# A decoder step on one core: split-weight slabs spaced 544 bytes apart, moving operands and PSUM columns taken from last to first

## The chip, the cores and the metric

The kernel runs on one core of one Trainium2 chip. The metric is device time in microseconds for one execution; lower is better. The kernel before took 2123.25 us (median of three runs, 2122.40 to 2123.27 us).

## What is computed

One inference step of a one-layer decoder for 264 tokens (256 of a prompt, 8 single samples), in fp32. The parts that make the work are products of a 2048-wide activation with large weight matrices:

```python
proj = rmsnorm(x) @ w_in                      # 2048 x 7168
x = x + concat(y_conv, y_ret) @ w_out         # 2048 x 2048; convolution and retention heads between
q = rmsnorm(x) @ w_q                          # 2048 x 2048, then top 16 of 128 x 128 product keys, 8 heads
hid = gelu(xn @ u_tab.T)                      # 16384 experts; the kernel computes all of them
x = x + (gate * hid) @ v_tab                  # gate is zero for experts that were not picked
y = rmsnorm(x) * g
```

The two expert tables are 16384 x 2048 each, and all of both pass through TensorE.

## The kernel before, in words

Tokens lie along the free dimension: an activation is kept as chunks of 128 channels by 264 tokens. Every weight matrix is cut into 128 x 128 blocks, eight of which make a half (`HALF = 8`); there are 688 halves of 512 KB. SyncE loads half after half into the four-slot ring `raw` (L533). ScalarE rounds each to the type fp32r in `whi` (`hi_half`, L634), VectorE subtracts to get the remainder `wlo` (`lo_half`, L1181), and TensorE uses both (`half`, L922 to L932). The activations are split in the same way, into `xhi`/`xlo`, `xghi`/`xglo` or `wexp_hi`/`wexp_lo`. For each of the eight blocks `c` of a half TensorE makes three matmuls into one PSUM bank (L929 to L931):

```python
nc.tensor.matmul(out, whi[:, s, c], mh[c], start=start and c == 0, stop=False)
nc.tensor.matmul(out, whi[:, s, c], ml[c], start=False, stop=False)
mm = nc.tensor.matmul(out, wlo[:, s, c], mh[c], start=False, stop=stop and c == HALF - 1)
```

The second operand is the stationary one (128 columns of 4 bytes, 512 bytes in each partition), the third the moving one (264 columns, 1056 bytes). A weight load and a matmul go out for each line. The halves thus hold 688 x 24 = 16512 matmuls of this form. Blocks of a half lie 512 bytes apart in `whi` and `wlo`, slots 4096 bytes apart; chunks of a moving operand lie 1056 bytes apart. [...]

Order and queues: SyncE waits for `lo_done` before it refills a slot; ScalarE waits for `raw_full` and, three halves back, `half_used`; VectorE for `hi_done`; TensorE for `lo_done` once per half. Between halves TensorE does the small work of the heads (L973 to L1013), sums over partitions (L961), key scores (L1057) and the routing batches with bf16 operands (L1102), for which VectorE builds `onehot1` and `gated1` (`batch_in`, L1768 and L1777). The buffer `pair` (L242) holds squares and normed chunks before the routing and again at the end. `route_mem` (L300) is a region out of which the routing's lists are carved; its size is `ROUTE` = 8448 elements.

Of the kernel before, what the change touches and what calls it, by code (L numbers as in the profile page):

```python
# [20 lines left out]
F32 = mybir.dt.float32  # L21
F32R = mybir.dt.float32r
U32 = mybir.dt.uint32
BF16 = mybir.dt.bfloat16
# [4 lines left out]
P = 128  # L29
D = 2048  # L30
NPROMPT, NSAMPLE = 256, 8
T = NPROMPT + NSAMPLE
# [9 lines left out]
HALF = 8  # L42
HCOLS = HALF * P
RING = 4
BANKS = 4

SQ_RING = 4

# [4 lines left out]
SPAN = 64  # L53
GB = 8
# [26 lines left out]
assert C_TAIL + (GROUPS - MIXED) * GROUP == TILES  # L81
assert W_CONV == BANKS * HEADS and W_CONV % (2 * BANKS) == 0
FREED_U0 = (T_HEADS + T_CONV) // BANKS
FREED_MAIN = FREED_U0 + LEAD * GROUP // BANKS
FREED_TAIL = FREED_MAIN + MIXED * OUTS_ROUND // BANKS
CONST_LOADS = 7
# [4 lines left out]

ROUTE_AT = 32
ROUTE = ((LEAD + 1) * GROUP - ROUTE_AT) * T
BATCH_AT = 31
LEAD_BATCHES, ROUND_BATCHES = {}, {}


def place_batches():
    n = 0
    for k in range(BATCH_AT, LEAD_TILES):  # L100
        many = min(1 + (k - BATCH_AT) % 2, BATCHES - n)
        LEAD_BATCHES[k] = tuple(range(n, n + many))
# [105 lines left out]
def build(nc, halves, xT, conv_state, ret_state, norm_mix, conv_w, gn_g, gn_b, norm_ffn, keysT, norm_fin,  # L208
          consts, out_yT, out_conv, out_pret, out_sret):
    with ExitStack() as ctx:  # L210
        def sb(name, shape, dt=F32, scope=ctx):
            return scope.enter_context(nc.sbuf_tensor(name, shape, dt))

        def sem(name):
            return ctx.enter_context(nc.semaphore(name))


        raw = sb("raw", [P, RING, HALF, P])
        whi = sb("whi", [P, RING, HALF, P], F32R)
        wlo = sb("wlo", [P, RING, HALF, P], F32R)  # L220

        xhi = sb("xhi", [P, CH, T], F32R)
        xlo = sb("xlo", [P, CH, T], F32R)
# [9 lines left out]
        i1T = sb("i1T", [P, T, 2], BF16)  # L233
# [3 lines left out]
        iota16 = sb("iota16", [P, NK], BF16)  # L237
        pair = sb("pair", [P, 2, T])
# [52 lines left out]
        hid = sb("hid", [P, (LEAD + 1) * GROUP, T])  # L291
        here = hid[:, LEAD_TILES:].rearrange("p a t -> p (a t)").rearrange("p (i b k t) -> p i b k t", i=2, b=BLOCKS, k=QUAD)
        scope = ExitStack()
        route_mem = sb("route_mem", [P, ROUTE], F32, scope)
        scope.close()
        wexp_hi = sb("wexp_hi", [P, GROUP, T], F32R)
        wexp_lo = sb("wexp_lo", [P, GROUP, T], F32R)


        onehot1 = sb("onehot1", [P, GB, SPAN], BF16)  # L300
        gated1 = sb("gated1", [P, 2, PARTS, GB, SPAN], BF16)
        onehot2 = sb("onehot2", [P, 2, GB, P], BF16)

# [8 lines left out]
        def carver(region):  # L312
            at = [0]

            def carve(*shape):
                n = int(np.prod(shape))
                at[0] += n
                assert at[0] <= ROUTE
                names = " ".join("abcd"[:len(shape)])
                return region[:, at[0] - n:at[0]].rearrange(f"p ({names}) -> p {names}",  # L320
                                                            **dict(zip("abcd", shape)))
            return carve
# [60 lines left out]
        half_used = sem("half_used")  # L383
        bank_free = [sem(f"bank_free{b}") for b in range(BANKS)]
        keep_in = sem("keep_in")
# [117 lines left out]
        def u_tile(g):  # L503
            return W_U0 if isinstance(g, int) and g == 0 else W_MAIN + (g - 1) * TILES_ROUND
# [6 lines left out]
        @block.sync  # L511
        def _(sp):
            def x_block(c):
                sp.dma_start(acc[:, 4 * c:4 * c + 4, :], xT[:, 4 * c:4 * c + 4, :]).then_inc(x_in[c], 16)

            def first_half(s):
                sp.dma_start(raw[:, s], halves[s]).then_inc(raw_full[s], 16)

            sp.dma_start(gains[:, 0, :], norm_mix).then_inc(gain_in, 16)
            x_block(0)  # L520
            first_half(0)
            x_block(1)
            x_block(2)
            first_half(1)
            x_block(3)
            first_half(2)
            sp.dma_start(keep[:], consts[:, 0:KEEP]).then_inc(keep_in, 16)
            first_half(3)

            def fetch(n, at):  # L530
                for s in range(RING):
                    sp.wait_ge(lo_done, n + s - (RING - 1))
                    sp.dma_start(raw[:, s], halves[at + s]).then_inc(raw_full[s], 16)  # L533

            turns = 2 * GROUP // RING
            with sp.Fori(1, 2 * (C_LEAD + GROUP) // RING) as r:
                fetch(r * RING, r * RING)
            with sp.Fori(1, LEAD) as g:
                for i in range(turns):
                    fetch(2 * (C_LEAD + g * GROUP) + i * RING, 2 * u_tile(g) + i * RING)  # L540
            with sp.Fori(0, MIXED) as g:
                n = 2 * (C_MAIN + g * TILES_ROUND)
                for i in range(turns):
                    fetch(n + i * RING, 2 * u_tile(g + LEAD) + i * RING)
                for i in range(turns):
                    fetch(n + 2 * GROUP + i * RING, 2 * v_tile(g) + i * RING)
            with sp.Fori(MIXED, GROUPS - 1) as g:
                for i in range(turns):
                    fetch(2 * (C_TAIL + (g - MIXED) * GROUP) + i * RING, 2 * v_tile(g) + i * RING)
            g = GROUPS - 1  # L550
            for i in range(turns):
                fetch(2 * (C_TAIL + (g - MIXED) * GROUP) + i * RING, 2 * v_tile(g) + i * RING)
            for b, (c, n) in enumerate(FINAL):
                sp.wait_ge(y_out, b + 1)
                sp.dma_start(out_yT[:, c:c + n, :], acc[:, c:c + n, :]).then_inc(stored, 16)
            sp.wait_ge(stored, len(FINAL) * 16)
            sp.wait_ge(conv_stored, 16)
            sp.wait_ge(st_stored, 32 * HEADS)
# [68 lines left out]
        def _(act):  # L627
# [8 lines left out]
            def ahead(r, k):  # L636

                hi_half(r, 2 * k + 2)
                hi_half(r, 2 * k + 3)
# [136 lines left out]
            r0 = W_CONV // 2  # L776
            ahead(r0, BANKS)
            head(HEADS + 1)
# [140 lines left out]

        @block.tensor  # L920
        def _(pe):
            def half(r, off, out, mh, ml, start, stop, waits=()):  # L922

                s = off % RING
                pe.wait_ge(lo_done, RING * r + off + 1)
                for c in range(HALF):
                    for sem_, need in (waits[c] if c in waits else ()):
                        pe.wait_ge(sem_, need)
                    nc.tensor.matmul(out, whi[:, s, c], mh[c], start=start and c == 0, stop=False)  # L929
                    nc.tensor.matmul(out, whi[:, s, c], ml[c], start=False, stop=False)  # L930
                    mm = nc.tensor.matmul(out, wlo[:, s, c], mh[c], start=False, stop=stop and c == HALF - 1)  # L931
                mm.then_inc(half_used, 1)  # L932

            def out_free(o4, off):
# [191 lines left out]
            for b, src in ((4, pick1), (5, pick2), (6, pgate)):  # L1126
                for t, (t0, n) in enumerate(TOK):
                    flat = src[:, t].rearrange("p h k -> p (h k)")
                    mm = nc.tensor.transpose(bank[b][:, t0:t0 + n], flat[0:n], ident[0:n, 0:n])
# [43 lines left out]
        def _(dve):  # L1173
            v = nc.vector
            ch = Chain(dve, dve_step)
# [340 lines left out]
            def pace():  # L1516

                n = paced[0]
                if n < 2 * (C_LEAD + BATCH_AT - 1) + 2:
                    lo_half(n // RING, n % RING)  # L1520
# [236 lines left out]
            def batch_in(n):  # L1757

                half, b, e = n // BATCHES, n % BATCHES, n % 2
                if n >= 2:  # L1760
                    dve.wait_ge(gb_used, n - 1)
                if n:
                    dve.wait_ge(gb_ready, n)

                def equal(out, ids, picks, k):

                    shape = [P, GB, k // 2, 2]
                    return v.tensor_tensor(out.rearrange("p t (a d) -> p t a d", d=2),  # L1768
                                           ids.rearrange("p (a d) -> p a d", d=2).unsqueeze(1).to_broadcast(shape),
                                           picks[:, tokens_of(b)].unsqueeze(2).to_broadcast(shape), ALU.is_equal)  # L1770

                ch.did(equal(onehot1[:], iota16[:, half * SPAN:(half + 1) * SPAN], i1T, SPAN))
                equal(onehot2[:, e], iota16[:], i2T, P)
                ch.wait()
                shape = [P, GB, SPAN // 2, 2]
                for part in range(PARTS):
                    last = v.tensor_tensor(gated1[:, e, part].rearrange("p t (a d) -> p t a d", d=2),  # L1777
                                           onehot1[:].rearrange("p t (a d) -> p t a d", d=2),
                                           gate_parts[:, part, tokens_of(b)].unsqueeze(2).to_broadcast(shape),
                                           ALU.mult)  # L1780
                last.then_inc(gb_ready, 1)
# [4 lines left out]

            while paced[0] < 2 * (C_LEAD + BATCH_AT - 1) + 2:
                pace()
            for n in range(BATCH_AT - 1, LEAD_TILES):
                ahead(C_LEAD // 2, n)  # L1790
# [67 lines left out]
            r = C_TAIL // 2 + (GROUPS - 1 - MIXED) * (GROUP // 2)  # L1858
# [85 lines left out]
```

## Time and profile before

| | before |
|---|---|
| median of three runs | 2123.25 us |
| span of the profiled execution | 2120.7 us |
| TensorE matmul (PE) busy in it | 2099.2 us, 99% |
| TensorE weight load (PEld) busy in it | 2087.6 us, 98% |
| VectorE (DVE) busy in it | 1441.5 us, 68% |
| ScalarE (ACT) busy in it | 963.0 us, 45% |
| TensorE clock over the span | 0.998 of full |

The profiled execution's own time stands in the profile as its span; the three runs differ from it by 1.7 to 2.6 us, which lie outside the span. Busy times of PE and PEld overlap, since the load for the next matmul runs beside the present one, and ends of matmuls are modelled; so the pace of TensorE is read from the starts of its matmuls. [...]

### The profile page before, as it was taken

Reading aid. Unit: us, or ns where it says so; the run is one execution under the profiler, and the core shown is the slowest. Engines: PE = TensorE matmul, PEld = TensorE weight load, DVE = VectorE, ACT = ScalarE, POOL = GpSimd, SP = SyncE. Lnnn points to the kernel's source line nnn. Section 1 sums busy time; section 2 is a strip of 40 time slices with the busy share of each in tenths; the row PEclk is TensorE's granted clock in tenths of the full one; section 3 lists DMA queues with packets and bytes.
Section 4 is the critical chain, followed back from the end, with each engine's and each line's share of the span. In section 5 each row is a group of like instructions: output and inputs, shape, how many; then the busy total and the mean of one; then the engine's idle time right before and its main releaser. Section 6 shows DMA issues by size and latency. Waiting matters only on the chain.

```text
span 2120.7 us, 46483 instructions
## 1 busy us (share of the span) xinstructions
PE 2099.2 (99%) x18585; PEld 2087.6 (98%) x18585; DVE 1441.5 (68%) x2700; ACT 963.0 (45%) x1343; POOL 68.4 (3%) x94
## 2 busy tenths in 40 slices
PE   8999999999999999999999999999999999999997
PEld 8999999999999999999999999999999999999997
DVE  8888876568888677755656656565645556666665
ACT  6666533444534344443434344443434344444444
POOL 1111000000000000000000000000000000000000
PEclk9999999999999999999999999999999999999999
DMA  8666555654455556675556565565656566656653
GB/s 296 222 217 216 189 180 182 199 176 152 159 188 179 179 189 213 207 245 184 195 198 212 187 213 196 195 204 194 212 188 205 174 216 203 215 202 201 205 180 123
DMA packets 115175, 418.39 MB, mean 197 GB/s; under 512 B 13600, under 2 KB 14112, under 8 KB 114752
## 3 DMA queue, kind: packets, MB, share of 16 engines
q1 hardware_dynamic: 100800, 365.29, 52.2%
q0 software_dynamic: 9888, 34.47, 5.0%
q10 hardware_dynamic: 4320, 16.22, 2.0%
q8 instruction: 128, 2.10, 0.4%
q14 instruction: 39, 0.32, 0.1%
HBM read 391.55 MB, written 24.29 MB: 196 GB/s over the span
## 4 chain that ended last, share of the span: by engine, by line
PE 98%; DVE 1%; ACT 0%; DMA 0%; issue 0%; DVEq 0%; SPq 0%; ACTq 0%
PE bank L929 32%; PE bank L930 31%; PE bank L931 31%; PE bank L1102 2%; PE bank L1057 1%; DVE wlo L1181 0%; PE bank L1002 0%; DMA acc<-xT 0%; DVE acc L1871 0%; PE bank L1013 0%; PE bank L1009 0%; PE bank L977 0%; PE bank L987 0%; PE bank L961 0%; DVE outer L1273 0%
## 5 line engine op out<-in xcount | busy, mean ns | idle before, releaser
L1181 DVE TENSOR_TENSOR wlo<-raw,whi 128x1024 fp32r<-128x1024 f32 x688 | 830.5, 1223 | 500.4 <-ACT whi L634 496.5
L634 ACT CAST whi<-raw 128x1024 fp32r<-128x1024 f32 x688 | 710.2, 1048 | 630.8 <-PE bank L931 624.7
L929 PE MATMUL bank<-xhi,whi 128*128 128x264 f32 x3200 | 911.5, 285 | 0.0
L930 PE MATMUL bank<-xlo,whi 128*128 128x264 f32 x3200 | 906.7, 283 | 0.0
L931 PE MATMUL bank<-xhi,wlo 128*128 128x264 f32 x3200 | 906.5, 283 | 0.0
L930 PEld LDWEIGHTS bank<-xlo,whi 128*128 128x128 f32 x3200 | 603.1, 188 | 0.0
L929 PEld LDWEIGHTS bank<-xhi,whi 128*128 128x128 f32 x3200 | 602.6, 188 | 0.2 <-issue 0.2
L931 PEld LDWEIGHTS bank<-xhi,wlo 128*128 128x128 f32 x3200 | 600.1, 188 | 0.0
L929 PE MATMUL bank<-xghi,whi 128*128 128x264 f32 x1152 | 333.5, 289 | 9.5 <-DVE wlo L1181 9.5
L929 PE MATMUL bank<-wexp_hi,whi 128*128 128x264 f32 x1152 | 328.0, 285 | 0.0
L930 PE MATMUL bank<-xglo,whi 128*128 128x264 f32 x1152 | 327.4, 284 | 0.0
L931 PE MATMUL bank<-xghi,wlo 128*128 128x264 f32 x1152 | 327.1, 284 | 0.0
L930 PE MATMUL bank<-wexp_lo,whi 128*128 128x264 f32 x1152 | 326.4, 283 | 0.0
L931 PE MATMUL bank<-wexp_hi,wlo 128*128 128x264 f32 x1152 | 326.1, 283 | 0.0
L929 PEld LDWEIGHTS bank<-xghi,whi 128*128 128x128 f32 x1152 | 218.0, 189 | 13.2 <-DVE wlo L1181 9.8
L930 PEld LDWEIGHTS bank<-xglo,whi 128*128 128x128 f32 x1152 | 217.9, 189 | 0.4
L930 PEld LDWEIGHTS bank<-wexp_lo,whi 128*128 128x128 f32 x1152 | 217.0, 188 | 0.0
L929 PEld LDWEIGHTS bank<-wexp_hi,whi 128*128 128x128 f32 x1152 | 217.0, 188 | 0.0
L931 PEld LDWEIGHTS bank<-xghi,wlo 128*128 128x128 f32 x1152 | 216.9, 188 | 0.0
L931 PEld LDWEIGHTS bank<-wexp_hi,wlo 128*128 128x128 f32 x1152 | 216.0, 187 | 0.0
L839 ACT ACTIVATE hid<-bank 128x264 f32<-128x264 f32 x128 | 49.9, 390 | 205.4 <-PE bank L931 204.0
L1815 DVE TENSOR_TENSOR acc<-bank,acc 128x264 f32<-128x264 f32 x256 | 99.3, 425 | 49.6 <-PE bank L931 49.6
(216 smaller groups left out, 1125.0 us busy)
## 6 DMA issues: line engine op xcount, KB each, us to landing
raw<-halves SPq DMA_DIRECT2D x688, 512.0 KB, 3.4
hid<-gates ACTq DMA_DIRECT2D x30, 528.0 KB, 4.9
gates<-stage POOLq DMA_DIRECT2D x17, 768.0 KB, 7.1
s_old<-ret_state POOLq DMA_DIRECT2D x8, 512.0 KB, 7.4
vs_all<-values POOLq DMA_DIRECT2D x8, 512.0 KB, 5.6
ret_sample<-s_new POOLq DMA_DIRECT2D x8, 512.0 KB, 4.2
gates<-route_mem POOLq DMA_DIRECT2D x5, 768.0 KB, 7.4
acc<-xT SPq DMA_DIRECT2D x4, 528.0 KB, 6.3
```

The lines of the kernel that those rows point to most:

```text
L634: nc.scalar.copy(whi[:, s], raw[:, s]).then_inc(hi_done, 1)
L839: nc.scalar.activation(hid[:, slot_of(g, k)], bank[b][:, 0:T].unsqueeze(1), ACT.Gelu)\
L929: nc.tensor.matmul(out, whi[:, s, c], mh[c], start=start and c == 0, stop=False)
L930: nc.tensor.matmul(out, whi[:, s, c], ml[c], start=False, stop=False)
L931: mm = nc.tensor.matmul(out, wlo[:, s, c], mh[c], start=False, stop=stop and c == HALF - 1)
L1057: mm = nc.tensor.matmul(bank[4 + b][0:n, t * NK:(t + 1) * NK], qs[:, b, t0:t0 + n], keys_sb[:, j, :], start=True, stop=True)
L1102: mm = nc.tensor.matmul(o, onehot2[:, e, t], gated1[:, e, part, t], start=part == 0, stop=part == PARTS - 1)
L1181: v.tensor_tensor(wlo[:, s], raw[:, s], whi[:, s].bitcast(F32), ALU.subtract).then_inc(lo_done, 1)
L1815: v.tensor_tensor(acc[:, j, :], bank[off % BANKS][:, 0:T], acc[:, j, :], ALU.add)\
```

## The change

It does three things.

1. The rows of `whi` and `wlo` get gaps: block `c` of a slot starts 544 bytes after block `c - 1` (`PITCH` = 128 + 264 % 128 = 136 elements), and each slot is 16 elements (`SKEW`) longer than its eight blocks, 4416 bytes in place of 4096. ScalarE and VectorE write and read the same elements as before, now as eight runs of 128.
2. In `half`, each matmul's moving operand and its PSUM columns are given with a step of minus one, from column 263 to column 0. The result in each PSUM column is the same sum.
3. To make room, `onehot1` becomes a view of `pair`, and `route_mem` shrinks to `LISTS` = 8320 elements.

```diff
+PITCH = P + T % P
+SKEW = 16
+LISTS = 8320
-        whi = sb("whi", [P, RING, HALF, P], F32R)
-        wlo = sb("wlo", [P, RING, HALF, P], F32R)
+        def staggered(name):
+            flat = sb(name, [P, RING, HALF * PITCH + SKEW], F32R)
+            return flat[:, :, 0:HALF * PITCH].rearrange("p r (c m) -> p r c m", c=HALF)[:, :, :, 0:P]
+
+        whi, wlo = staggered("whi"), staggered("wlo")
-        route_mem = sb("route_mem", [P, ROUTE], F32, scope)
+        route_mem = sb("route_mem", [P, LISTS], F32, scope)
-        onehot1 = sb("onehot1", [P, GB, SPAN], BF16)
+        onehot1 = pair[:].rearrange("p a t -> p (a t)").bitcast(BF16)[:, 0:GB * SPAN].rearrange("p (t k) -> p t k", t=GB)
+            def from_last(x):
+                return x[..., ::-1] if len(x.shape) == 2 else x.rearrange("p a t -> p (a t)")[:, ::-1]
+
             def half(r, off, out, mh, ml, start, stop, waits=()):
                 s = off % RING
                 pe.wait_ge(lo_done, RING * r + off + 1)
+                back = out[:, ::-1]
                 for c in range(HALF):
                     for sem_, need in (waits[c] if c in waits else ()):
                         pe.wait_ge(sem_, need)
-                    nc.tensor.matmul(out, whi[:, s, c], mh[c], start=start and c == 0, stop=False)
-                    nc.tensor.matmul(out, whi[:, s, c], ml[c], start=False, stop=False)
-                    mm = nc.tensor.matmul(out, wlo[:, s, c], mh[c], start=False, stop=stop and c == HALF - 1)
+                    high, low = from_last(mh[c]), from_last(ml[c])
+                    nc.tensor.matmul(back, whi[:, s, c], high, start=start and c == 0, stop=False)
+                    nc.tensor.matmul(back, whi[:, s, c], low, start=False, stop=False)
+                    mm = nc.tensor.matmul(back, wlo[:, s, c], high, start=False, stop=stop and c == HALF - 1)
                 mm.then_inc(half_used, 1)
```

## Rows read from the trace of the kernel before

**Rows 1.** The page: busy time of each engine, share of the span, instructions.
```profile
PE 2099.2 (99%) x18585; PEld 2087.6 (98%) x18585; DVE 1441.5 (68%) x2700; ACT 963.0 (45%) x1343; POOL 68.4 (3%) x94
```

**Rows 2.** The page: the chain that ended last, by engine and by line.
```profile
PE 98%; DVE 1%; ACT 0%; DMA 0%; issue 0%; DVEq 0%; SPq 0%; ACTq 0%
PE bank L929 32%; PE bank L930 31%; PE bank L931 31%; PE bank L1102 2%; PE bank L1057 1%; DVE wlo L1181 0%; PE bank L1002 0%; DMA acc<-xT 0%; DVE acc L1871 0%; PE bank L1013 0%; PE bank L1009 0%; PE bank L977 0%; PE bank L987 0%; PE bank L961 0%; DVE outer L1273 0%
```

**Rows 3.** PE's waits, longest first: us in total, times, longest.
```profile
PE bank L929 <- DVE wlo L1181: 9.5, 1, 9.5
PE bank L961 <- DVE stats L1227: 0.9, 1, 0.9
```

**Rows 4.** Groups of PE by form: out<-moving,stationary, shapes, count, busy us, mean ns.
```profile
L929 PE MATMUL bank<-xhi,whi 128*128 128x264 f32 x3200 | 911.5, 285 | 0.0
...
L929 PE MATMUL bank<-xghi,whi 128*128 128x264 f32 x1152 | 333.5, 289 | 9.5 <-DVE wlo L1181 9.5
L929 PE MATMUL bank<-wexp_hi,whi 128*128 128x264 f32 x1152 | 328.0, 285 | 0.0
...
L961 PE MATMUL bank<-pair,keep 128*128 128x264 f32 x6 | 1.7, 386 | 0.0
```

**Rows 5.** Windows: us, busy and count of PE, PEld, DVE, ACT, POOL, clock, DMA.
```profile
1900.00:2000.00 100.00, 100.00 (x830) 100.00 (x830) 65.38 (x103) 41.99 (x51) 0.00 (x0) 1.00 0.61 207
...
2100.00:2121.00 21.00, 9.57 (x74) 8.88 (x72) 10.69 (x19) 3.76 (x10) 0.00 (x0) 0.81 0.26 103
```

**Rows 6.** Timeline of PE, first matmul of each block: start us, us, line.
```profile
1898.72 0.28 PE L929 MATMUL bank<-xhi,whi 128*128 128x264 f32 x1
...
1901.98 0.29 PE L929 MATMUL bank<-xhi,whi 128*128 128x264 f32 x1
...
1902.36 0.28 PE L929 MATMUL bank<-xhi,whi 128*128 128x264 f32 x1
...
1902.71 0.28 PE L929 MATMUL bank<-xhi,whi 128*128 128x264 f32 x1
...
1904.88 0.29 PE L929 MATMUL bank<-xhi,whi 128*128 128x264 f32 x1
...
1905.26 0.28 PE L929 MATMUL bank<-xhi,whi 128*128 128x264 f32 x1
...
1905.61 0.28 PE L929 MATMUL bank<-xhi,whi 128*128 128x264 f32 x1
...
1907.42 0.28 PE L929 MATMUL bank<-xhi,whi 128*128 128x264 f32 x1
```

**Rows 7.** The chain in order of time, one routing batch: start us, us, pieces.
```profile
763.26 1.42 PE bank L1102 x48
```

**Rows 8.** Timeline: the fp32 sums over partitions, merged: start us, us, count.
```profile
26.04 1.06 PE L961 MATMUL bank<-pair,keep 128*128 128x264 f32 x4
```

**Rows 9.** Groups of PEld by form: beside fp32r, beside fp32, of a transpose, 8 columns.
```profile
L930 PEld LDWEIGHTS bank<-xlo,whi 128*128 128x128 f32 x3200 | 603.1, 188 | 0.0
...
L977 PEld LDWEIGHTS bank<-qT,kT 128*128 128x128 f32 x32 | 4.2, 192 | 0.0
...
L973 PEld LDWEIGHTS bank<-keep,vT 128*128 128x128 f32 x16 | 2.2, 139 | 0.8
...
L1057 PEld LDWEIGHTS bank<-hid 128*8 128x8 f32 x32 | 1.5, 86 | 1.9
```

**Rows 10.** Groups of ACT and DVE: busy us, mean ns, idle before and its releaser.
```profile
L634 ACT CAST whi<-raw 128x1024 fp32r<-128x1024 f32 x688 | 710.2, 1048 | 630.8 <-PE bank L931 624.7 <-DMA raw<-halves 4.8
...
L1181 DVE TENSOR_TENSOR wlo<-raw,whi 128x1024 fp32r<-128x1024 f32 x688 | 830.5, 1223 | 500.4 <-ACT whi L634 496.5 <-issue 1.1 <-DVE acc L1815 0.7
...
L1777 DVE TENSOR_TENSOR gated<-onehot,stats 128x512 bf16<-128x512 bf16 x198 | 72.0, 420 | 0.0
...
L1768 DVE TENSOR_TENSOR onehot<-iota,i1T 128x512 bf16<-128x512 bf16 x66 | 27.8, 421 | 34.8 <-PE bank L1102 34.8
...
L1273 DVE TENSOR_TENSOR outer<-vs_all,kT 128x1024 f32<-128x1024 f32 x8 | 17.5, 2184 | 0.0
```

More of the change, by code:

```diff
@@ L317, in carve @@
                 at[0] += n
-                assert at[0] <= ROUTE
+                assert at[0] <= region.shape[-1]
                 names = " ".join("abcd"[:len(shape)])
@@ L1770, in equal @@
                                            picks[:, tokens_of(b)].unsqueeze(2).to_broadcast(shape), ALU.is_equal)
-                ch.did(equal(onehot1[:], iota16[:, half * SPAN:(half + 1) * SPAN], i1T, SPAN))
+                ch.did(equal(onehot1, iota16[:, half * SPAN:(half + 1) * SPAN], i1T, SPAN))
                 equal(onehot2[:, e], iota16[:], i2T, P)
@@ L1777, in batch_in @@
                     last = v.tensor_tensor(gated1[:, e, part].rearrange("p t (a d) -> p t a d", d=2),
-                                           onehot1[:].rearrange("p t (a d) -> p t a d", d=2),
+                                           onehot1.rearrange("p t (a d) -> p t a d", d=2),
                                            gate_parts[:, part, tokens_of(b)].unsqueeze(2).to_broadcast(shape),
```

## The prediction

> **What bounds the kernel now.** I read the page first. PE is busy 99% of the span [rows 1], at a clock of 1.00 [rows 5], and the chain that ended last is PE for 98%, nearly all of it on the three matmul lines of `half` [rows 2]. The waits say that this is work and not waiting: PE waits 9.5 us once, for the first half, and under 1 us after that [rows 3]. So the time is a pace times a count. The count is the 16512 matmuls of the three lines, 3 x (3200 + 1152 + 1152), with the first line's three operand pairs in [rows 4]. The pace must come from starts, since the mean of 285 ns in the groups is a latency and the matmuls overlap. In a stretch with nothing else on PE, 72 matmuls (24 blocks) take 1907.42 - 1898.72 = 8.70 us [rows 6], 120.8 ns each; the window around it has 830 in 100 us at a clock of 1.00 [rows 5]. 16512 x 120.8 ns = 1995 us; routing, heads, sums, and some 20 us at both ends without such matmuls [rows 3, 5] make the rest.
>
> [...]
>
> Is it the weight load? A load of 8 columns takes 86 ns, of 128 columns 188 ns [rows 9]: 0.85 ns for a column, 109 ns for 128. That is under 120.8, so the load alone does not set the pace. Beside these matmuls the load takes 188 ns, and 192 beside the fp32 ones, so it is the moving stream that loses time. [...] And the pace depends on the place in memory: in [rows 6] one block of three matmuls takes 0.38 us (1901.98 to 1902.36), the next 0.35, and exactly eight blocks (2.90 us) later the same pair comes again, while slots, DMAs and the other engines' work have moved on. From block to block the moving operand shifts by 1056 bytes and the stationary one by 512, so their distance changes by 32 bytes modulo 256, and eight blocks bring it back. I infer that both reads of TensorE meet in parts of the memory that repeat every 256 bytes or a multiple, and that the moving read gives way.
>
> **The change part by part.** *Direction.* [...] I take twice the present price, between the two ends, since a read that gives way once is out of step for part of the longer meeting: surplus 2 x 2.7 = 5.4 ns, won 2.5 ns x 16512 = 41 us.
>
> *Stagger.* With 544 bytes to a block the distance of the two operands stays fixed over a half, 1056 - 544 = 512; the slots differ by 4416 = 64 modulo 256. The present distances pass through all eight steps of 32 bytes, the new ones through four steps of 64 in the ring. The blocks' times now lie between 0.35 and 0.38 [rows 6], so a mean over fewer distances can move by some 2% either way at most; I take nothing for the mean and keep it in the range.
>
> *Reversed moving read and PSUM write.* No matmul of before has a step of minus one. [...] Bounds: nothing, and half rate, 225 ns as in [rows 8]. [...]
>
> *ScalarE and VectorE.* The cast and the subtraction write eight runs of 128 in place of one of 1024. They take 1.05 and 1.22 us [rows 10] per half of 24 x 120.8 ns = 2.90 us. The worst strided row, L1273 with 2.18 us for as many elements [rows 10], would still fit under one half, but with the other work VectorE would come to 1441 + 688 x 0.96 = 2102 us, as late as PE. Runs of 512 bytes are nearer to the unbroken rows, so I take zero, hidden under PE's half; the idle time in front of both, 631 and 500 us, is the cover. No wait is added and no DMA moved; a faster PE asks for its 512 KB every 2.84 us, and the DMA share of 0.61 [rows 5] rises by 2%.
>
> *Room.* `onehot1` in `pair` has the same 128 x 512 bf16 form for L1768 and L1777, 421 and 420 ns [rows 10]; `pair` is idle during the routing. The smaller `route_mem` moves no instruction. Zero, covered by VectorE's idle time; without that cover the 66 and 198 instructions are 100 us in all.
>
> Sum: -41 us. From the profiled span 2120.7 to 2080, and on the median, 2.6 us higher, 2082 us.
>
> **The rivals.** *No change.* If what counts is the time that both reads spend in one part, longer and fewer meetings cancel: 2123 us, within 4 us. [...]
>
> [...]
>
> *Slower, reversed operands at half rate.* 225 ns in place of 120.8: +104 ns x 16512 = 1720 us, 3843 us. [...]
>
> **How the numbers follow.** Faster 0.48: 0.38 around the forecast, 2037 to 2119, and 0.10 below, down to 1993. No change 0.16. Held up behind the load 0.24. Half rate 0.12. What this measurement can tell from no change is about 0.2%, 4 us. The likeliest is 2082 us, its own range 2037 to 2119. To hold 8 in 10 the range must take in the held-up case: 1993 to 2684; the half-rate case and the edges are left out. Faster 0.48, same 0.16, slower 0.36.
>
> **What would show it.** Right: in a stretch as in [rows 6] 72 matmuls take 8.3 to 8.6 us; the pair of 0.38 and 0.35 is gone, and halves of the four slots differ instead. No change: 8.7 us. [...] Half rate: 16 us. L634 and L1181 keep their 1048 and 1223 ns; if they grow and PE begins to wait for `wlo`, the part on ScalarE and VectorE is wrong. [...]

## The result: 0.3% slower, and the profile after

The changed kernel takes 2129.27 us (six runs, 2128.80 to 2129.68) against 2123.12 us for the kernel before beside it: ratio 1.0031, 95% interval 1.0021 to 1.0041. The forecast was 2082 us. The profiled execution's span is 2127.0 us, against 2120.7.

The page after, first the busy times, then the chain that ended last by engine and by line, then groups (busy us, mean ns of one, idle before and its releaser). L941 to L943 are the three matmul lines that were L929 to L931, L641 is the cast (L634), L1193 the subtraction (L1181):

```profile
PE 2105.6 (99%) x18585; PEld 2093.9 (98%) x18585; DVE 1440.8 (68%) x2700; ACT 961.5 (45%) x1343; POOL 68.6 (3%) x94
...
PE 98%; DVE 1%; DMA 0%; ACT 0%; issue 0%; DVEq 0%; SPq 0%; ACTq 0%
PE bank L941 31%; PE bank L943 31%; PE bank L942 31%; PE bank L1114 2%; PE bank L1069 1%; DVE wlo L1193 0%; PE bank L1014 0%; DMA raw<-halves 0%; DMA acc<-xT 0%; DVE acc L1883 0%; PE bank L1021 0%; PE bank L1025 0%; PE bank L989 0%; PE bank L999 0%; ACT whi L641 0%
...
L1193 DVE TENSOR_TENSOR wlo<-raw,whi 128x1024 fp32r<-128x1024 f32 x688 | 830.6, 1223 | 505.8 <-ACT whi L641 502.6
L641 ACT CAST whi<-raw 128x1024 fp32r<-128x1024 f32 x688 | 709.0, 1046 | 635.1 <-PE bank L943 629.4
...
L941 PE MATMUL bank<-xhi,whi 128*128 128x264 f32 x3200 | 912.7, 285 | 0.0
...
L941 PEld LDWEIGHTS bank<-xhi,whi 128*128 128x128 f32 x3200 | 603.6, 189 | 0.2 <-issue 0.2
```

The bound is where it was [rows 1, 2]: PE 99% busy, 98% of the chain. The cast takes 1046 ns and the subtraction 1223, as in [rows 10], so the eight runs of 128 cost ScalarE and VectorE nothing. A load takes 189 ns, against 188 in [rows 9]. What changed is the pace of the matmuls. In the window 1900 to 2000 us (columns as in [rows 5]) 824 fit where 830 did, at the same granted clock of 1.00:

```profile
1900.00:2000.00 100.00, 100.00 (x824) 100.00 (x823) 66.15 (x105) 42.02 (x52) 0.00 (x0) 1.00 0.62 208
```

The timeline of the first matmul of five halves in turn, that is of slots 2, 3, 0, 1 and again 2:

```profile
1898.40 0.29 PE L941 MATMUL bank<-xhi,whi 128*128 128x264 f32 x1
...
1901.34 0.29 PE L941 MATMUL bank<-xhi,whi 128*128 128x264 f32 x1
...
1904.28 0.28 PE L941 MATMUL bank<-xhi,whi 128*128 128x264 f32 x1
...
1907.19 0.28 PE L941 MATMUL bank<-xhi,whi 128*128 128x264 f32 x1
...
1910.08 0.29 PE L941 MATMUL bank<-xhi,whi 128*128 128x264 f32 x1
```

Before, every half took 2.90 us, and the blocks within it differed [rows 6]. Now the blocks of a half are alike and the halves differ: 2.94 us from slot 2, 2.94 from slot 3, 2.91 from slot 0, 2.89 from slot 1. Over the whole trace a product of `xhi` settles at 120.3 ns in slots 0 and 1 and at 122.5 in slots 2 and 3 (the mean of the last twelve gaps in a half; the median over all halves); those of `xghi` and `wexp_hi` settle at 120.3 in slots 0, 1 and 3 and at 122.5 in slot 2. Taken over all gaps from one matmul of the three lines to the next (gaps of 150 ns and more, which hold other work or a wait, are left out), the means go from 120.94 to 121.59 ns for `xhi`, from 120.80 to 120.96 for `xghi` and from 120.80 to 120.83 for `wexp_hi`. With 9516, some 3340 and 3426 such gaps that is 6.2 + 0.5 + 0.1 = 6.8 us, about the 6.2 us lost. So the loss is in the pace of these three lines, goes by slot, and is nearly all that of `xhi`, which has two slow slots of four. With one slow slot of four the other operands come out where they were.

### The profile page after: what moved, and what is told of

It is laid out like the page before. It is cut to its first block, busy times and chain, and to the rows that moved or that the text cites. A ratio compares the mean times of both kernels' runs of the same rounds, so it can differ in the third digit from the quotient of the medians.

```text
span 2127.0 us, 46483 instructions
## 1 busy us (share of the span) xinstructions
PE 2105.6 (99%) x18585; PEld 2093.9 (98%) x18585; DVE 1440.8 (68%) x2700; ACT 961.5 (45%) x1343; POOL 68.6 (3%) x94
## 4 chain that ended last, share of the span: by engine, by line
PE 98%; DVE 1%; DMA 0%; ACT 0%; issue 0%; DVEq 0%; SPq 0%; ACTq 0%
PE bank L941 31%; PE bank L943 31%; PE bank L942 31%; PE bank L1114 2%; PE bank L1069 1%; DVE wlo L1193 0%; PE bank L1014 0%; DMA raw<-halves 0%; DMA acc<-xT 0%; DVE acc L1883 0%; PE bank L1021 0%; PE bank L1025 0%; PE bank L989 0%; PE bank L999 0%; ACT whi L641 0%
## 5 line engine op out<-in xcount | busy, mean ns | idle before, releaser
L1193 DVE TENSOR_TENSOR wlo<-raw,whi 128x1024 fp32r<-128x1024 f32 x688 | 830.6, 1223 | 505.8 <-ACT whi L641 502.6
L641 ACT CAST whi<-raw 128x1024 fp32r<-128x1024 f32 x688 | 709.0, 1046 | 635.1 <-PE bank L943 629.4
L943 PE MATMUL bank<-xhi,wlo 128*128 128x264 f32 x3200 | 913.9, 286 | 0.0
L941 PE MATMUL bank<-xhi,whi 128*128 128x264 f32 x3200 | 912.7, 285 | 0.0
L941 PEld LDWEIGHTS bank<-xhi,whi 128*128 128x128 f32 x3200 | 603.6, 189 | 0.2 <-issue 0.2
L943 PEld LDWEIGHTS bank<-xhi,wlo 128*128 128x128 f32 x3200 | 601.7, 188 | 0.0
L941 PE MATMUL bank<-xghi,whi 128*128 128x264 f32 x1152 | 334.4, 290 | 9.1 <-DVE wlo L1193 9.1
L941 PE MATMUL bank<-wexp_hi,whi 128*128 128x264 f32 x1152 | 328.9, 286 | 0.0
L943 PE MATMUL bank<-xghi,wlo 128*128 128x264 f32 x1152 | 327.7, 284 | 0.0
L943 PE MATMUL bank<-wexp_hi,wlo 128*128 128x264 f32 x1152 | 326.8, 284 | 0.0
L941 PEld LDWEIGHTS bank<-xghi,whi 128*128 128x128 f32 x1152 | 217.2, 189 | 12.8 <-DVE wlo L1193 9.3
L943 PEld LDWEIGHTS bank<-xghi,wlo 128*128 128x128 f32 x1152 | 217.0, 188 | 0.0
L941 PEld LDWEIGHTS bank<-wexp_hi,whi 128*128 128x128 f32 x1152 | 216.5, 188 | 0.0
L943 PEld LDWEIGHTS bank<-wexp_hi,wlo 128*128 128x128 f32 x1152 | 216.5, 188 | 0.0
```

What stands on the lines that cost most here:

```text
L641: nc.scalar.copy(whi[:, s], raw[:, s]).then_inc(hi_done, 1)
L941: nc.tensor.matmul(back, whi[:, s, c], high, start=start and c == 0, stop=False)
L943: mm = nc.tensor.matmul(back, wlo[:, s, c], high, start=False, stop=stop and c == HALF - 1)
L1193: v.tensor_tensor(wlo[:, s], raw[:, s], whi[:, s].bitcast(F32), ALU.subtract).then_inc(lo_done, 1)
```

## The experiments

In every experiment the kernel before took 2122.1 to 2123.1 us (median) beside it. Where no interval is given, the time is that of a single run.

**The two parts alone.** e1 keeps the spacing and takes the operands from first to last:

```diff
-                back = out[:, ::-1]
-                    high, low = from_last(mh[c]), from_last(ml[c])
+                back = out
+                    high, low = mh[c], ml[c]
```

> The spacing of 544 bytes alone, with moving operands and PSUM columns first to last as in the kernel before. If the 6 us of the change come from the fixed distances that the spacing makes, and the direction does nothing: 2126 to 2132 us, with slots that differ from each other. If they come from the direction: 2120 to 2125 us. If my first theory is right that direction cuts the number of meetings, but the spacing ate the gain: 2160 us or more.

Measured: 2125.63 us, ratio 1.0013 (1.0004 to 1.0022). e2 is the kernel before with only the order of moving operands and PSUM columns turned:

```diff
+                back = out[:, ::-1]
+                    high, low = from_last(mh[c]), from_last(ml[c])
-                    nc.tensor.matmul(out, whi[:, s, c], mh[c], ...)
+                    nc.tensor.matmul(back, whi[:, s, c], high, ...)
```

> The direction alone, with blocks 512 bytes apart as before. My first theory (fewer meetings, at twice the price): 2082 us. If the direction does nothing: 2121 to 2126 us, with the blocks' pattern of eight steps kept in another order. If the direction costs the 6 us: 2129 us.

Measured: 2121.59 us, ratio 0.9995 (0.9986 to 1.0004). The windows 1900 to 2000 us of e1 and of e2:

```profile
1900.00:2000.00 100.00, 100.00 (x831) 100.00 (x831) 66.81 (x108) 43.02 (x53) 0.00 (x0) 1.00 0.62 209
```

```profile
1900.00:2000.00 100.00, 100.00 (x830) 100.00 (x829) 65.89 (x103) 41.52 (x51) 0.00 (x0) 1.00 0.61 206
```

831 and 830 matmuls, as before. Turning the order neither wins the 41 us of the *Direction* term nor costs anything. But neither part alone is as slow as both together, so it is not one part that is bad.

The window of e1 holds `xhi` alone, and a mean over four slots that differ. Over the whole trace of e1 `xhi` settles at 121.4, 121.4, 120.3 and 119.8 ns in slots 0 to 3, and `wexp_hi` at 120.3, 123.6, 120.3 and 122.7. So the forward read, too, has a pace that goes by slot, and over a wider range than the turned one. The first matmul of a half from slot 3 and that of the next half, 2.87 us later:

```profile
1911.88 0.28 PE L941 MATMUL bank<-xhi,whi 128*128 128x264 f32 x1
...
1914.75 0.29 PE L941 MATMUL bank<-xhi,whi 128*128 128x264 f32 x1
```

**Does the length of the load set the pace?** The forecast is added up from a surplus of 7.9 ns in each matmul's 120.8 (5.4 ns left and 2.5 won), which the load beside it is said to cause. This surplus is the author's estimate; no run shows it. e3 halves the load of two lines in three, in the kernel before:

```diff
+                    n = 64 if c < HALF - 1 else P
-                    nc.tensor.matmul(out, whi[:, s, c], ml[c], ...)
-                    mm = nc.tensor.matmul(out, wlo[:, s, c], mh[c], ...)
+                    nc.tensor.matmul(out[0:n], whi[:, s, c, 0:n], ml[c], ...)
+                    mm = nc.tensor.matmul(out[0:n], wlo[:, s, c, 0:n], mh[c], ...)
```

> As the kernel before, but in seven of eight blocks the second and third matmul load only 64 of the 128 stationary columns (half of the output rows are left out there); 688 x 14 = 9632 matmuls stream beside or after a load of half the length. [...] If the surplus is the matmul's own: 2123 us.

Measured: 2122.06 us, beside 2122.79. The groups of its loads, and its window:

```profile
L929 PEld LDWEIGHTS bank<-xhi,whi 128*128 128x128 f32 x3200 | 600.8, 188 | 0.2 <-issue 0.2
L931 PEld LDWEIGHTS bank<-xlo,whi 128*64 128x64 f32 x2800 | 377.5, 135 | 0.0
```

```profile
1900.00:2000.00 100.00, 100.00 (x829) 100.00 (x828) 65.87 (x103) 41.51 (x51) 0.00 (x0) 1.00 0.61 206
```

A load of 64 columns takes 135 ns in place of 188, and 829 matmuls go through as before. The shorter loads win nothing. (One load of three is still whole here; e13 and e14 below show that this matters.) e4 shortens the moving operand of the same two lines to 128 columns:

```diff
+                def few(x):
+                    return x[:, 0:128] if len(x.shape) == 2 else x[:, :, 0:128]
-                    nc.tensor.matmul(out, whi[:, s, c], ml[c], ...)
+                    nc.tensor.matmul(out[:, 0:128], whi[:, s, c], few(ml[c]), ...)
```

> As the kernel before, but the second and third matmul of each block stream only the first 128 of the 264 columns (the rest of their sums is left out): 11008 short streams beside full loads. If the load and its handing over set the pace of 120.8 ns, the time stays at 2123 us. If the stream sets it, these matmuls fall to what a load needs, some 109 to 112 ns: 11008 x 9 to 12 ns less, 1990 to 2026 us.

Measured: 2040.26 us. Its timeline, one block, the start of the next and that of the block nine after the first:

```profile
1899.70 0.34 PE L932 MATMUL bank<-xhi,whi 128*128 128x264 f32 x1
1899.88 0.22 PE L933 MATMUL bank<-xlo,whi 128*128 128x128 f32 x1
1899.94 0.27 PE L934 MATMUL bank<-xhi,wlo 128*128 128x128 f32 x1
1900.05 0.34 PE L932 MATMUL bank<-xhi,whi 128*128 128x264 f32 x1
...
1902.81 0.34 PE L932 MATMUL bank<-xhi,whi 128*128 128x264 f32 x1
```

Nine blocks take 3.11 us, 345.6 ns each. Each block has three whole loads, so these follow each other every 115 ns on the mean; if the full line keeps its 120.8, 112.4 are left for each short one. That is near the load's own pace for 128 columns (the estimate in the prediction was 109), so a load doesn't bound a matmul of 264 columns, but is only some 5 to 8 ns short of it.

**Does the distance decide?** e5 is the changed kernel without the 16 elements per slot, so that 4352 bytes, a multiple of 256, lie between slots, and one distance modulo 256 holds for a whole operand:

```diff
-SKEW = 16
+SKEW = 0
```

> The changed kernel without the 64 bytes per slot: all four slots now have the distance that slot 0 has in the changed kernel, where its matmuls stand 120.3 ns apart in the steady halves. If the distance between moving operand and weights decides and slots 2 and 3 carry the loss: every half at 120.3 ns, 0.6 ns less than before for the xhi operands and 0.2 ns for the others, 7 us in all: 2116 us. If the loss comes from the reversal or from the spacing as such: 2126 to 2130 us.

Measured: 2112.85 us, ratio 0.9955 (0.9942 to 0.9969): faster than both kernels. e6 is e5 with the moving operands 128 bytes further:

```diff
+        shift = sb("shift", [P, 32])
         xhi = sb("xhi", [P, CH, T], F32R)
```

> As the run with one distance for all slots, and all moving operands lie 128 bytes further on, so that every half has the distance that slot 2 has in the changed kernel, where matmuls stand 122.4 ns apart. If the distance decides: 1.6 to 2 ns more than before for each of 16512 matmuls, 2148 to 2154 us. If it does not: the same as the run with one distance.

Measured: 2148.91 us, ratio 1.0123 (1.0108 to 1.0139). The first matmul of five halves in turn in e5, and the windows of e5 and e6:

```profile
1898.98 0.28 PE L941 MATMUL bank<-xhi,whi 128*128 128x264 f32 x1
...
1901.87 0.28 PE L941 MATMUL bank<-xhi,whi 128*128 128x264 f32 x1
...
1904.75 0.28 PE L941 MATMUL bank<-xhi,whi 128*128 128x264 f32 x1
...
1907.64 0.28 PE L941 MATMUL bank<-xhi,whi 128*128 128x264 f32 x1
...
1910.53 0.28 PE L941 MATMUL bank<-xhi,whi 128*128 128x264 f32 x1
```

```profile
1900.00:2000.00 100.00, 100.00 (x833) 100.00 (x833) 65.30 (x101) 41.53 (x51) 0.00 (x0) 1.00 0.62 206
```

```profile
1900.00:2000.00 100.00, 100.00 (x819) 100.00 (x818) 65.39 (x102) 41.90 (x53) 0.00 (x0) 1.00 0.61 200
```

All four slots of e5 take 2.89 us, 120.27 ns a matmul, with gaps of 120.0, 120.0 and 120.8 ns over and over. In e6 they all take 2.94 us, 122.5 ns on the mean, and 819 fit where 833 did. 128 bytes of place are worth 36 us. e15 puts the same 128 bytes ahead of the weights, so that both operands move and their distance is e5's:

```diff
+        shift = sb("shift", [P, 32])
         whi, wlo = staggered("whi"), staggered("wlo")
```

> The kernel of e5 with the 128 extra bytes of e6 put ahead of the weights in place of ahead of the moving operands: both now lie 128 bytes later, and their distance is that of e5. Theory one, the distance of moving operand and weights decides: 2113 us as e5, every matmul at 120.3 ns. Theory two, the place of the moving operand by itself modulo 256 decides (it is that of e6): 2149 us.

Measured: 2112.10 us, its window:

```profile
1900.00:2000.00 100.00, 100.00 (x834) 100.00 (x833) 65.31 (x101) 41.36 (x51) 0.00 (x0) 1.00 0.60 205
```

834, as fast as e5. So it is the distance of the two, not the place of either. e2 agrees: it reads its operands turned and passes all eight distances (first byte of the moving chunk less first byte of the weight block, modulo 256, by the addresses in the built program). Over its whole trace the blocks run at 120.3 ns a matmul at distances 0, 160, 192 and 224, at 120.6 at 32, and at 121.4 to 122.0 at 64, 96 and 128. That its mean is that of the kernel before is a coincidence of two different patterns.

**Is the turned order needed?** e9 is e5 with the order from first to last (the diff of e1):

> The kernel of e5 (544 bytes per block, nothing extra per slot, so that one distance modulo 256 bytes holds for all slots and blocks of an operand), with moving operands and PSUM columns taken from first to last again. Theory one, only the distance matters: the same 2113 us as e5 (2112.85), a steady 120.3 ns per matmul. Theory two, the last-to-first order is needed to hold the good pace: in e1 (forward, spaced) slot 0, which has this same distance, ran at about 121.2 ns on xhi and 120.5 on wexp, so this kernel should run at about 121 to 121.3 ns in every half, 0.7 to 1.0 ns more than e5 on 16512 matmuls, 2125 to 2131 us.

Measured: 2126.39 us, ratio 1.0018 (1.0008 to 1.0027). e12 turns the moving read, but not the PSUM columns:

```diff
-                back = out[:, ::-1]
+                back = out
```

> The kernel of e5 with the moving operands still read from last to first but the PSUM columns written from first to last, so every product stands in the wrong token's column (no work is left out). e5 (both reversed) takes 2113 us, e9 (neither) 2126 us at the same distance. Theory one, it is the order of the moving read against the weight load that holds the pace at 120.3 ns: 2113 us, steady 120.0/120.0/120.8. Theory two, it is the order of the PSUM write: 2126 us, with the 117 to 124 ns pattern of e9 on xhi.

Measured: 2113.13 us. The windows of e9 and of e12:

```profile
1900.00:2000.00 100.00, 100.00 (x826) 100.00 (x825) 66.05 (x106) 42.28 (x51) 0.00 (x0) 1.00 0.62 208
```

```profile
1900.00:2000.00 100.00, 100.00 (x834) 100.00 (x833) 64.95 (x102) 42.22 (x51) 0.00 (x0) 1.00 0.61 205
```

With the same distance, first to last gives 121.4 ns for `xhi`, with gaps from 117.1 to 124.1 ns that repeat every six matmuls, and 120.5 for `wexp_hi`; last to first gives 120.27 everywhere. The order of the moving read makes that; the order of the PSUM write makes no difference (2113.13 against 2112.85).

| us | all eight distances | four, by slot | one distance | the same, 128 bytes on |
|---|---|---|---|---|
| first to last | 2123.1 (before) | 2125.6 (e1) | 2126.4 (e9) | |
| last to first | 2121.6 (e2) | 2129.3 (after) | 2112.9 (e5) | 2148.9 (e6) |

**What does the moving read meet?** e11 cuts the loads of two lines in three to 32 columns at e5's distance, e13 does the same at e6's, and e14 cuts all three lines of blocks one to six at e6's:

```diff
+                    n = 32 if c < HALF - 1 else P              # e11, e13; in e14: 0 < c < HALF - 1
-                    nc.tensor.matmul(back, whi[:, s, c], low, ...)
+                    nc.tensor.matmul(back[0:n], whi[:, s, c, 0:n], low, ...)
```

> The kernel of e5 with 32 stationary columns in place of 128 in the second and third line of seven blocks of eight (their products for the other 96 output channels are left out): three quarters of the weight bytes of these lines aren't read. Theory one, the pace at a good distance is that of the moving stream alone: 120.3 ns still, 2113 us. [...]

Measured: 2112.72 us; the groups of its loads and its window:

```profile
L941 PEld LDWEIGHTS bank<-xhi,whi 128*128 128x128 f32 x3200 | 601.7, 188 | 33.9 <-issue 0.2
...
L943 PEld LDWEIGHTS bank<-xlo,whi 128*32 128x32 f32 x2800 | 302.1, 108 | 0.0
```

```profile
1900.00:2000.00 100.00, 100.00 (x834) 94.13 (x833) 65.30 (x101) 41.77 (x51) 0.00 (x0) 1.00 0.60 206
```

The short loads take 108 ns in place of 188, and the pace is still 120.27. So at this distance two loads of three at a quarter of their length win nothing; the third is still whole.

> The kernel of e6 (one distance for all slots, the slow one: 2148.9 us, 122.5 ns a matmul) with 32 stationary columns in place of 128 in the second and third line of seven blocks of eight, as in e11 (the products for the other 96 output channels are left out). Theory one, the 2.2 ns by which the slow distance is slower than the fast one are meetings with the weight load that runs beside the matmul: with three quarters of the loaded columns gone from 14 of 24 lines, 0.44 to 0.58 of the difference goes, 16 to 21 us by columns, and the more the fewer of the remaining columns lie in the slow place: 2113 to 2133 us, with the gaps beside a short load nearer to 120.3 than to 122.5 ns. Theory two, the moving read meets something else at that distance (not the load): 2149 us still.

Measured: 2145.84 us, 3.1 us less than e6, with 819 in the window:

```profile
1900.00:2000.00 100.00, 100.00 (x819) 93.18 (x818) 64.53 (x102) 42.27 (x54) 0.00 (x0) 1.00 0.62 205
```

> The kernel of e6 (the slow distance, 2148.9 us, 122.5 ns a matmul) with 32 stationary columns in all three lines of blocks one to six of each half (blocks zero and seven whole; the products for 96 of 128 output channels of those six blocks are left out). In e13 only two lines of three were short, and the pace stayed at 122.5 ns. Theory one, what the moving read meets is the whole load that was left there (that of the first line): with all loads short, 18 of 24 matmuls lose most of their 2.2 ns, 18/24 x 2.2 x 16512 = 27 us less, 2119 to 2124 us. Theory two, the meeting is not with the load's columns at all: 2143 to 2149 us, as e13.

Measured: 2121.59 us. Its timeline from block one of a half to block one of the next, and its window:

```profile
1901.77 0.28 PE L943 MATMUL bank<-xhi,whi 128*32 128x264 f32 x1
...
1903.57 0.28 PE L943 MATMUL bank<-xhi,whi 128*32 128x264 f32 x1
...
1903.94 0.29 PE L943 MATMUL bank<-xhi,whi 128*128 128x264 f32 x1
...
1904.31 0.28 PE L943 MATMUL bank<-xhi,whi 128*128 128x264 f32 x1
...
1904.67 0.28 PE L943 MATMUL bank<-xhi,whi 128*32 128x264 f32 x1
```

```profile
1900.00:2000.00 100.00, 100.00 (x829) 92.39 (x828) 66.18 (x105) 41.27 (x50) 0.00 (x0) 1.00 0.60 206
```

From block one to block six of a half five blocks take 1.80 us, 120.0 ns a matmul; the next three, among them the two whole ones, take 1.10 us, 122.2 ns. Over all halves it is 120.3 ns in the short blocks and 122.1 to 122.5 in the rest. The slow distance has lost its price wherever no whole load is near. So the other party is the load: ScalarE and VectorE write at the addresses that the load reads, but e14 leaves their writes as they are. (A short load also covers only 128 bytes, half of the 256, and its matmul fills 32 of 128 PSUM partitions, so this gives no price per loaded column.) e13 alone would have said the opposite: with one whole load in three left, nearly the whole price stayed. Why one in three is enough is open. For the same reason e3 and e11, with one whole load in three, prove little by themselves; but 120.3 ns with short loads at the slow distance are also what e5 has with whole loads at the good one, so there the length of the loads costs nothing that shows. No run is without loads, so a cost that every load has, whatever its length, is not excluded.

**What does the surplus go with?** e5 wins 0.6 ns a matmul, and shorter loads win no more. Is there a fixed part in each of the 120.3 ns that are left, or do they go with the columns? e7 takes moving operands of 512 columns, in the kernel before (in halves without waits inside, blocks 0 to 6):

```diff
+                    if wide and c < HALF - 1:
+                        of, hi2, lo2 = wide
+                        high, low = (x[:, c:c + 2].rearrange("p a t -> p (a t)")[:, 0:512] for x in (hi2, lo2))
+                        nc.tensor.matmul(of[:], whi[:, s, c], high, ...)
+                        ...
+                        continue
```

> As the kernel before, but seven of eight blocks stream 512 columns in place of 264 in all three matmuls (the 248 columns after the block's own come from the next block and land in unused PSUM columns; the sums that are used stay the same). [...] If it goes with the columns (264 in 120.5, 0.456 ns each): 234 ns, about 3740 us. [...]

Measured: 3592.89 us. The 3740 us of the expectation took too many wide matmuls; 13188 ran. The timeline has no such count in it, the first of twelve wide ones and the matmul after them:

```profile
1899.80 0.40 PE L932 MATMUL bank<-xhi,whi 128*128 128x512 f32 x1
...
1902.59 0.29 PE L936 MATMUL bank<-xhi,whi 128*128 128x264 f32 x1
```

2.79 us for twelve, 232.5 ns each. Against 120.3 (e5) to 120.8 (before) for 264 columns that is 112 ns for 248 more, 0.45 ns a column, and nearly nothing per matmul. e8 and e10 ask whether the bytes matter. e8 takes the upper two bytes of the same elements as bf16 in the second and third line of the kernel before, e10 does so for the weights in e5 and has a dense bf16 tile as moving operand:

```diff
-                    nc.tensor.matmul(out, whi[:, s, c], ml[c], ...)
+                    nc.tensor.matmul(out, upper(whi[:, s, c]), upper(ml[c]), ...)           # e8
+                    nc.tensor.matmul(back, upper(whi[:, s, c]), dense[:, ::-1], ...)        # e10
```

> As the kernel before, but the second and third matmul of each block take only the upper two bytes of each of their operands' elements, as bf16 at the same addresses with a step of two (so low bits are left out of these terms). [...] If it belongs to a stream over 1056 bytes, whatever the type: 2123 us.

Measured: 2166.12 us, slower. One block of e8 and the start of the eighth block after its first:

```profile
1899.97 0.37 PE L932 MATMUL bank<-xhi,whi 128*128 128x264 f32 x1
1900.18 0.29 PE L933 MATMUL bank<-xlo,whi 128*128 128x264 bf16 x1
1900.31 0.28 PE L934 MATMUL bank<-xhi,wlo 128*128 128x264 bf16 x1
1900.34 0.37 PE L932 MATMUL bank<-xhi,whi 128*128 128x264 f32 x1
...
1902.93 0.37 PE L932 MATMUL bank<-xhi,whi 128*128 128x264 f32 x1
```

Eight blocks in 2.96 us, 370 ns each (an uneven 0.21, 0.13, 0.03 us, so only the sum says something).

> The kernel of e5 with the second and third line of each block taking bf16 operands: as stationary operand the upper halves of the same weight elements (two bytes of every four), as moving operand a dense bf16 tile of 264 columns, 528 bytes in place of 1056, filled with one small constant. The sums of the two remainder terms are thus left out. In e8, where the bf16 moving operand was read with a step of two over the same 1056 bytes, it was no faster than fp32r (about 125 ns). [...] Theory two, the surplus belongs to the column whatever its type and layout (0.452 ns each, as the 512-column run showed): 120 ns still, 2113 us.

Measured: 2116.20 us. One block of e10 and the start of the sixth block after its first:

```profile
1899.67 0.37 PE L945 MATMUL bank<-xhi,whi 128*128 128x264 f32 x1
1899.88 0.29 PE L946 MATMUL bank<-dense,whi 128*128 128x264 bf16 x1
1900.00 0.28 PE L947 MATMUL bank<-dense,wlo 128*128 128x264 bf16 x1
1900.03 0.37 PE L945 MATMUL bank<-xhi,whi 128*128 128x264 f32 x1
...
1901.84 0.37 PE L945 MATMUL bank<-xhi,whi 128*128 128x264 f32 x1
```

Six blocks in 2.17 us, 120.6 ns a matmul: half the bytes, and no faster than fp32r. The type changes inside each block here, though, and a cost of that change could hide a gain. bf16 by itself stands in the routing batches of the kernel before, 48 matmuls of 64 columns and the matmul after them:

```profile
763.11 1.57 PE L1102 MATMUL bank<-gated,onehot 128*128 128x64 bf16 x48
764.52 0.37 PE L929 MATMUL bank<-xhi,whi 128*128 128x264 f32 x1
```

By starts that is 1.41 us for 48, 29.4 ns each, where the piece of [rows 7] gives 1420 / 48 = 29.6. Per column it is 0.459 ns for 64 columns in bf16, 0.456 for 264 in fp32r (120.3 ns, e5) and 0.454 for 512 in fp32r (232.5 ns, e7): the pace goes with the columns, within about 1%, and leaves next to nothing per matmul.

## Why the prediction was wrong

*What a matmul costs.* This step failed, and with it the size of the forecast. The surplus of 7.9 ns, out of which the forecast wins 2.5, was the author's estimate, and with it the lower end of the range, 1993 us (7.9 x 16512 = 130 us less); no run shows it. What the runs showed in its place is 0.45 to 0.46 ns a column and next to nothing per matmul (64 columns in the routing batches, 264 in e5, 512 in e7), 119 to 121 ns for 264. Of the 7.9 ns the fastest kernel that was tried wins 0.6 a matmul: the 10 us of e5. (The forward read of `xhi` from slot 3 of e1, 119.8 ns, is another 0.5 ns faster; no run holds it for all operands.) One row of one width can't tell a cost per column from a cost per matmul; at a cost per column the row of 64 columns allowed up to 122.1 ns for 264 (264 x 29.6 / 64), and this should have been in the sum as a bound.

*The moving read gives way.* Right in kind, far too large. The eight-block pattern [rows 6] was the distance modulo 256, as inferred (e5, e6, e15), and the load is the other party (e14). But for the turned read its price lies between nothing and 2.2 ns a matmul by the distance, and the mean of before is 0.6 ns above e5, not 7.9. The length of the load has no part in the 120.3 ns that is left: in e14 short loads have the same. The two reads are not independent in their pace: e6 has 122.5 ns and e15 120.3 by the distance of the two, and in e14 the difference is gone where the loads are short.

*Direction.* The 41 us are the author's estimate. That the turned order makes the two reads meet less often and for longer, no run shows; nor did a row show that the cost follows the number of meetings, and twice the price for each was a choice. e2 measures the whole term as nothing (-1.2 us, with an interval that holds zero). Direction has another effect: it decides which distances are good. At a held distance the turned read settles at one of two mean paces, 120.3 or 122.5 ns (e5, e6); the forward read has more of them, from 119.8 to 123.6 ns (e1 by slot; e9 beats through gaps of 117 to 124 ns on `xhi` and comes out at 121.4). The pace per distance was not in the forecast as a mechanism, only as an uncertainty.

*Stagger.* The bound was right (2% either way) and the value taken, nothing for the mean, was not. Here lies the sign of the result. With 64 bytes more per slot `xhi` spends two slots of four at 122.5 ns and the other operands one of four, where the mean of before was 120.8 to 120.9. Without these 64 bytes the same change is 0.45% faster than before (e5), and with the moving operands 128 bytes further it is 1.2% slower (e6). The rows of before couldn't name the good distance, since they show the forward read alone: at a distance of 64 the forward read ran at 119.8 ns (e1), the turned one at 122.5.

*Reversed moving read and PSUM write.* The forecast has nothing for them, and nothing it is: e2 for both (2121.59 us against 2122.79), e12 for the PSUM write by itself (2113.13 us without it and 2112.85 with it). The rival at half rate, 225 ns a matmul and 3843 us, is out.

*ScalarE, VectorE, room.* Right: 1046 and 1223 ns, and no new wait on PE (9.1 us once, on `wlo`, as in [rows 3]).

*The rivals.* *No change* was the nearest: the turned order by itself wins nothing on the mean (e2). It missed by the slots' distances: 2129 lies 2 us above its band. *Held up behind the load* is out: with the turned read no distance that was tried costs more than 2.2 ns, where the 2684 us of this case need 34 a matmul, so the upper end of the range was far too wide. That the measured time lies inside the range is owed to this rival, which did not happen, and says nothing for the mechanism. Of what would show it, the steady stretch with "halves of the four slots differ instead" came true, and the 8.3 to 8.6 us for 72 matmuls did not: 1907.19 - 1898.40 = 8.79 us.

## To carry to other kernels

Before an edit is priced by what is left over a floor, get the floor from two widths of the same operation, or price it by both splits of one row. When a change moves buffers, work out the distance of the operands that are read together, slot by slot, and time one held distance against another by a small pad, in the order in which the operand will be read; an edit that looks like noise (64 bytes a slot) can hold its whole sign. And a change of two parts is tried as a table of both, since neither part alone shows what the pair does.

## What the runs showed of the hardware

- At a granted clock of 1.00 matmul columns went through at 0.45 to 0.46 ns each, 2.2 a ns: 64 columns in bf16 (29.4 ns, before), 264 (120.3, e5) and 512 (232.5, e7) in fp32r, the last with VectorE busy for 34 of 100 us in place of 65 and a DMA share of 0.34 in place of 0.61. The fp32 matmuls of the sums take nearly twice that: (1060 - 386) / 3 = 225 ns for 264 columns [rows 4, 8], 0.85 ns a column.
- In these runs the pace of the matmuls went by the distance modulo 256 bytes between moving operand and weights. For the read from last to first, by the addresses in the built programs, distances (moving operand less weights) of 0, 32, 160, 192 and 224 settled at 120.3 ns a matmul and 64, 96 and 128 at 122.5 (after, e5, e6). For the read from first to last the order is another (e1): 119.8 at 64, 120.3 to 120.5 at 96, 128 and 224, 121.4 at 0 and 192, 122.7 at 32, 122.8 to 123.6 at 160. That the load is the other party was tested for the turned read alone: with short loads the 122.5 of e6 fell to 120.3 (e14).
- PSUM columns written from last to first cost nothing (2112.85 us with, 2113.13 without, e5 and e12), and moving operands read so cost nothing where all distances pass (2121.59 against 2122.79, e2).
- Loads of 32, 64 and 128 fp32r columns take 108, 135 and 188 ns (e11, e3), and whole loads followed each other every 115 ns on the mean in e4.
